# Modulation in column groups, a split input projection, and norms folded into the next modulation

**Trace summary.** One profiled execution on the slowest core, in us unless ns is written; L12 is line 12 of the kernel. 1 busy time (PEld: TensorE's weight loads), 2 busy tenths in 40 slices (PEclk: granted clock), 3 DMA queues, 4 the chain that ended last, 5 costly groups with the idle time before them and its releaser, 6 DMA issues. The chain is left out here.

```text
span 2786.9 us, 30641 instructions
## 1 busy us (share of the span) xinstructions
PE 2249.1 (81%) x10891; PEld 1466.6 (53%) x10891; DVE 1582.3 (57%) x2136; ACT 1240.5 (45%) x1383; POOL 343.7 (12%) x296
## 2 busy tenths in 40 slices
PE   8899978887669339999999519777943999999990
PEld 3455664444348326666666315455732666666660
DVE  0100025554662458888888450278435888888874
ACT  0100022221350337777777430066230777777763
POOL 0000001111100301111111010100012011111111
PEclk9999999898789569999999859899975999999995
DMA  8511122331201369999999631200115999999964
GB/s 288 191 60 58 48 74 91 97 99 48 71 1 31 140 226 389 384 384 384 378 389 390 210 121 52 61 7 1 31 49 182 397 382 386 383 381 384 388 257 147
DMA packets 220653, 560.25 MB, mean 201 GB/s; under 512 B 18378, under 2 KB 104840, under 8 KB 220560
## 3 DMA queue, kind: packets, MB, share of 16 engines
q1 hardware_dynamic: 214420, 538.11, 51.9%
q0 software_dynamic: 6144, 20.98, 3.2%
HBM read 526.12 MB, written 32.94 MB: 201 GB/s over the span
## 5 line engine op out<-in xcount | busy, mean ns | idle before, releaser
L1885 DVE TENSOR_TENSOR low<-raw,high 128x2048 fp32r<-128x2048 f32 x288 | 654.2, 2285 | 60.5 <-ACT high L1811 60.5
L1811 ACT CAST high<-raw 128x2048 fp32r<-128x2048 f32 x288 | 551.2, 1915 | 161.8 <-PE psum L1762 152.1
L1760 PE MATMUL psum<-high,rows_split 128*80 128x512 f32 x1024 | 408.7, 399 | 12.7 <-DVE low L1885 12.7
L1761 PE MATMUL psum<-low,rows_split 128*80 128x512 f32 x1024 | 404.8, 395 | 0.0
L1762 PE MATMUL psum<-high,rows_split 128*80 128x512 f32 x1024 | 401.4, 392 | 0.0
L329 PE MATMUL psum<-area,memory 128*128 128x512 f32 x544 | 278.8, 594 | 4.2 <-SPq L349 1.6
L1885 DVE TENSOR_TENSOR low<-memory,high 128x2048 fp32r<-128x2048 f32 x96 | 219.4, 2286 | 20.2 <-ACT high L1811 20.2
L1811 ACT CAST high<-memory 128x2048 fp32r<-128x2048 f32 x96 | 183.1, 1908 | 70.5 <-PE psum L1762 64.0
L1760 PE MATMUL psum<-high,hid_split 128*80 128x512 f32 x512 | 203.1, 397 | 0.0
L1760 PEld LDWEIGHTS psum<-high,rows_split 128*80 128x80 f32 x1024 | 152.3, 149 | 94.7 <-DVE low L1885 14.6
L1761 PE MATMUL psum<-low,hid_split 128*80 128x512 f32 x512 | 201.4, 393 | 0.0
(11 more groups left out here) (237 smaller groups left out, 3202.3 us busy)
## 6 DMA issues: line engine op xcount, KB each, us to landing
raw<-in_w_exp_gate SPq DMA_DIRECT2D x64, 2048.0 KB, 11.2
raw<-in_w_exp_down SPq DMA_DIRECT2D x48, 2048.0 KB, 11.7
raw<-in_w_exp_up SPq DMA_DIRECT2D x32, 2048.0 KB, 11.7
memory<-in_w_exp_up SPq DMA_DIRECT2D x32, 2048.0 KB, 12.3
memory<-in_w_mod SPq DMA_DIRECT2D x48, 1024.0 KB, 5.2
memory<-in_w_exp_down SPq DMA_DIRECT2D x16, 2048.0 KB, 12.2
memory<-in_w_in_even SPq DMA_DIRECT2D x16, 1024.0 KB, 5.4
y_rows<-area SPq DMA_DIRECT2D x15, 512.0 KB, 2.6
```

Of the source, the lines that this page charges most:

```text
L1760: nc.tensor.matmul(out, x, high[:, c, :], start=(h == 0 and c == 0), stop=False)
L1761: nc.tensor.matmul(out, x, low[:, c, :], start=False, stop=False)
L1811: nc.scalar.copy(dst, raw).then_inc(S["high"], 1)
L1885: nc.vector.tensor_tensor(out, raw, high, ALU.subtract).then_inc(S["low"], 1)
```

**Timings so far.**

| stretch (us) | phase | PE busy | DMA GB/s |
|---|---|---|---|
| 0:105 | modulation of layer 0 | 89.1 | 243 to 352 |
| 105:120 | turn and modulate | 10.7 | 19 |
| 120:400 | input projection of layer 0 (from 118) | 274.6 | 1 to 63 |
| 400:640 | most of the recurrence | 191.8 | 43 to 243 |
| 1000:1560 | experts of layer 0 | 537.9 | 358 to 393 |

**Computes.**

```python
def modulation(cvec, w, b):            # w: 1024 x 6144 in each layer
    m = jnp.einsum('nd,de->ne', jax.nn.silu(cvec), w) + b
    return [t[:, None, :] for t in jnp.split(m, 6, axis=-1)]

for l in range(DEPTH):                 # DEPTH = 2
    mp, ms = modulation(c_ctx[None, :], w_mod[l], b_mod[l]), modulation(c, w_mod[l], b_mod[l])
    hp, hs = yp * (1 + mp[1]) + mp[0], ys * (1 + ms[1]) + ms[0]
    # mixer: p = h @ w_in (1024 x 4096 in layer 0), heads, out = mixed @ w_out
    yp = layer_norm(ALPHA * yp + mp[2] * out_p, ln_g[l, 0], ln_b[l, 0])
    ys = layer_norm(ALPHA * ys + ms[2] * out_s, ln_g[l, 0], ln_b[l, 0])
    hp, hs = yp * (1 + mp[4]) + mp[3], ys * (1 + ms[4]) + ms[3]
    ffp, ffs = (expert_choice_ffn(h, ...) for h in (hp, hs))
    yp = layer_norm(ALPHA * yp + mp[5] * ffp, ln_g[l, 1], ln_b[l, 1])
    ys = layer_norm(ALPHA * ys + ms[5] * ffs, ln_g[l, 1], ln_b[l, 1])
```

**Modification.**

- The modulation of layer 0 is cut into three column groups of 2048. Group 0 (the first mixer's shift and scale) is all that the first phase computes. The other two are computed inside the input projection, one product set after each of the steps 2 to 17. In each product the four 512-column blocks go to four column groups of TensorE, and write partitions 32j and 32j+1 of one PSUM bank. In the recurrence the same form is used with 384 columns, 8 product sets for each head.
- The input projection splits inputs and weights into a high and a low fp32r part and forms three products (high-high, high-low, low-high) with 320 moving columns, twice for each weight block (256 in the token-major part).
- `ln_g` and `ln_b` are folded into the scale and shift of the modulation that follows. The rows themselves are multiplied by `ln_g` and added to `ln_b` in the router phase or the odd projection, on VectorE, and stored there. The norms load their rows tile by tile.

```diff
+def mod_product(k, bank, slot, c, width=512):
+    for j in range(4):
+        last = k.nc.tensor.matmul(bank[32 * j:32 * j + 2, 0:width], k.silu_c[:, c, :], slot[:, width * j:width * (j + 1)],
+                                  start=(c == 0), stop=(c == KC - 1))
+    return last
...
 def phase_modulation(k, a):
...
+            for c in range(KC):
+                pe.wait_ge(landed[c], 16)
+                last = mod_product(k, k.bank(3), slots[c], c)
+            last.then_inc(summed, 1)
...
+def phase_modulate_split(k, l, shift, scale, tag):
...
+                nc.scalar.copy(k.hh[:, c, :], tmp[:, c % 2, :]).then_inc(high, 1)
...
+                nc.vector.tensor_tensor(k.hl[:, c, :], tmp[:, c % 2, :], k.hh[:, c, :], ALU.subtract).then_inc(low, 1)
...
 def phase_project_even(k, a):
...
+            for e in range(24):
...
+                for c in range(KC):
+                    wh, wl = k.wh[u % 2][:, c, cols], k.wl[u % 2][:, c, cols]
+                    for w, x in ((wh, k.hh), (wh, k.hl), (wl, k.hh)):
+                        for part in range(2):
+                            last = nc.tensor.matmul(k.bank(2 * part + e % 2)[:, 0:HALF], w, x[:, c, part * HALF:(part + 1) * HALF],
+                                                    start=(c == 0 and w is wh and x is k.hh),
+                                                    stop=(c == KC - 1 and w is wl))
+                last.then_inc(done, 1)
+                if 2 <= e < 2 + MS:
+                    x = e - 2
+                    pe.wait_ge(m_landed[x % 2], 16 * (x // 2 + 1))
+                    mod_product(k, k.bank(4 + x // KC), slots[x % 2], x % KC).then_inc(m_done, 1)
...
+            for u in range(12, UNITS):
...
+                        for x, w in ((k.hh, wh), (k.hh, wl), (k.hl, wh)):
+                            last = nc.tensor.matmul(k.bank(4 + g % 2)[:, 0:UNIT], x[:, c, tok], w,
...
+                nc.scalar.copy(k.wh[u % 2], raw[u % 2]).then_inc(high, 1)
...
+                nc.vector.tensor_tensor(k.wl[u % 2], raw[u % 2], k.wh[u % 2], ALU.subtract).then_inc(low, 1)
...
 def phase_hgrn(k, a):
...
-    halves_at = {-1: [0, 1, 2, 3], 0: [4], 1: [5], 2: [6], 3: [7], 4: [8], 5: [9], 6: [10], 7: [11]}
+    mod_at = {-1: [0, 1], 0: [2], 1: [3], 2: [4], 3: [5], 4: [6], 5: [7]}
...
-                    for c in range(4 * part, 4 * part + 4):
-                        last = nc.tensor.matmul(k.bank(5)[0:2, 0:UNIT], k.silu_c[:, c, :], k.wst[x % MSLOTS][:, c, :],
-                                                start=(c == 0), stop=(c == KC - 1))
...
+                    mod_product(k, k.bank(5), m_slots[x % MSLOTS], x, MOD_TILE).then_inc(S["m_done"], 1)
...
 def phase_residual_norm(k, a, l, which):
...
-            for t in range(TILES):
-                pool.wait_ge(S["scaled"], t + 1)
-                nc.gpsimd.tensor_tensor(k.y[:, t, :], k.y[:, t, :], ln_b, ALU.add).then_inc(S["ready"], 1)
...
+                nc.vector.tensor_tensor(k.fold_scale, scale, g, ALU.mult)
+                c.link(nc.vector.tensor_tensor(k.fold_shift, scale, b, ALU.mult))
+                c.link(nc.vector.tensor_tensor(k.fold_shift, k.fold_shift, move, ALU.add))
...
 def phase_router(k, a, l):
...
             for t in range(TILES):
-                nc.vector.scalar_tensor_tensor(out=k.y[:, t, :], in0=scale_rows[:, t // LAT_TILES, :], scalar=1.0,
+                nc.vector.tensor_tensor(k.y[:, t, :], k.y[:, t, :], k.g_row, ALU.mult).then_inc(S["multiplied"], 1)
+                dve.wait_ge(S["multiplied"], t + 1)
+                nc.vector.tensor_tensor(k.y[:, t, :], k.y[:, t, :], k.b_row, ALU.add).then_inc(S["affine"], 1)
+                dve.wait_ge(S["affine"], t + 1)
+                nc.vector.scalar_tensor_tensor(out=hb[:, t, :], in0=k.scale_rows[:, t // LAT_TILES, :], scalar=1.0,
                                                in1=k.y[:, t, :], op0=ALU.add, op1=ALU.mult).then_inc(S["scaled"], 1)
+                dve.wait_ge(S["scaled"], t + 1)
+                nc.vector.tensor_tensor(hb[:, t, :], hb[:, t, :], k.shift_rows[:, t // LAT_TILES, :],
+                                        ALU.add).then_inc(S["shifted"], 1)
```

More of the change, by code:

```diff
@@ L95, in h, with g_row, b_row, scale_rows @@
     @property
+    def g_row(self):
+        return self.at(10240, D)
+    @property
+    def b_row(self):
+        return self.at(10240 + D, D)
+    @property
+    def scale_rows(self):
+        return self.at(12288, 2 * D).rearrange("p (g n) -> p g n", g=2)
+    @property
+    def shift_rows(self):
+        return self.at(14336, 2 * D).rearrange("p (g n) -> p g n", g=2)
+    @property
     def h(self):
         return self.at(self.H, 5120).rearrange("p (c n) -> p c n", c=KC)
+    def rounded(self, name, start, columns):
+        place = start + 53200 - AREA if start < AREA else start - AREA
+        return self.nc.alloc_sbuf_tensor_at(name, [P, columns], F32R, offset=self.base + 4 * place)[:, 0:columns]
     def tensor(self, stack, name, columns, dtype=F32):
@@ L183, with mod_slot, mod_block, bias_block @@
 N_IN0, N_OUT, N_IN1 = 16, 4, 6
-BASE_IN0 = MOD_UNITS
-BASE_OUT0 = BASE_IN0 + N_IN0
+BASE_OUT0 = 0
 BASE_IN1 = BASE_OUT0 + N_OUT
 BASE_OUT1 = BASE_IN1 + N_IN1
+GROUP = 2048
+def mod_slot(weight, l, group, c):
+    return weight[l, c * P:(c + 1) * P, group * GROUP:(group + 1) * GROUP]
+def mod_block(tile, j):
+    return tile[32 * j:32 * j + 2]
+def bias_block(a, l, group, j):
+    return bass.AP(tensor=a["b_mod"].tensor, offset=l * 6 * D + group * GROUP + 512 * j, ap=[[0, 2], [1, 512]])
+def mod_product(k, bank, slot, c, width=512):
[3 more added lines that the diff above has]
+    return last
+def mod_columns(k, group, bank):
+    dst = k.mod[0][:, 16 * group:16 * group + 16, :].rearrange("p (j b) g -> p b j g", j=4)
+    return k.nc.vector.tensor_copy(dst, bank.rearrange("p (b j r) -> p b j r", b=4, j=4)[:, :, :, 0:2])
 def phase_modulation(k, a):
     nc = k.nc
-    rows = k.at(k.scr, 128)
-    mrows, bias = k.at(k.RING, 6 * D)[0:2], k.at(k.RING + 6 * D, 6 * D)[0:2]
+    rows, bias, sums = k.at(k.scr, 128), k.at(k.scr + 128, 512), k.at(k.scr + 640, 512)
+    ln_rows = k.at(k.scr + 1152, 128)
+    slots = [k.at(k.RING + GROUP * c, GROUP) for c in range(KC)]
     sc = k.silu_c
@@ L199, in phase_modulation @@
     rows_turned, cols_ready, sc_ready = k.sem("rows_turned"), k.sem("cols_ready"), k.sem("sc_ready")
-    LEAD = WSLOTS
-    bias_in, row_ready, mod_turned, rows_out = (k.sem(n) for n in ("bias_in", "row_ready", "mod_turned", "mod_rows_out"))
+    bias_in, cleared, summed, rows_ready, turned, columns = (
+        k.sem(n) for n in ("mod_bias_in", "mod_cleared", "mod_summed", "mod_rows_ready", "mod_turned", "mod_columns"))
+    landed = [k.sem(f"mod_landed{c}") for c in range(KC)]
+    ln_in, ln_turned = k.sem("ln_rows_in"), k.sem("ln_rows_turned")
+    k.in_landed = [k.sem(f"in_landed{s}") for s in range(2)]
     with nc.Block() as block:
@@ L214, in _ @@
             sp.dma_start(rows[ROW_DG:N_ROWS], a["diff_norm_g"]).then_inc(rows_in, 16)
[L215 to L224, removed]
+            for j, name in enumerate(("ln_g", "ln_b")):
+                sp.dma_start(ln_rows[32 * j:32 * j + 32],
+                             a[name].rearrange("l w (r n) -> (l w r) n", n=P)).then_inc(ln_in, 16)
+            for c in range(KC):
+                sp.dma_start(slots[c], mod_slot(a["w_mod"], 0, 0, c)).then_inc(landed[c], 16)
+            sp.wait_ge(cleared, 1)
+            for j in range(4):
+                sp.dma_start(mod_block(bias, j), bias_block(a, 0, 0, j)).then_inc(bias_in, 16)
             for t in range(LAT_TILES):
@@ L268, in _ @@
[L268 to L274, removed]
@@ new lines, in _, with rounded_inputs @@
+            mod_columns(k, 0, k.bank(0)).then_inc(columns, 1)
+            dve.wait_ge(columns, 1)
+            nc.vector.tensor_scalar(k.mod[0][:, SC1:SC1 + KC, :], k.mod[0][:, SC1:SC1 + KC, :], 1.0, None, ALU.add)
+def rounded_inputs(k):
+    k.hh, k.hl = (k.rounded(n, at, 5120).rearrange("p (c n) -> p c n", c=KC) for n, at in (("h_high", k.MX), ("h_low", k.H)))
+    high, low = (k.rounded(n, at, 4096) for n, at in (("in_high", k.WST + 4096), ("in_low", 20480)))
+    k.wh, k.wl = ([x[:, 2048 * s:2048 * s + 2048].rearrange("p (c n) -> p c n", c=KC) for s in range(2)] for x in (high, low))
@@ new lines, in phase_modulate_split, with _, round_high, subtract @@
+def phase_modulate_split(k, l, shift, scale, tag):
+    nc = k.nc
+    turned, whole, lat_out, ctx_out, high, low = (
+        k.sem(f"{n}_{tag}") for n in ("turned", "whole", "lat_out", "ctx_out", "high", "low"))
+    tmp = k.at(k.scr + 1152, 2 * NT).rearrange("p (b n) -> p b n", b=2)
+    with nc.Block() as block:
+        @block.tensor
+        def _(pe):
+            for c in range(KC):
+                if c >= 2:
+                    pe.wait_ge(lat_out, c - 1)
+                    pe.wait_ge(ctx_out, c - 1)
+                for t in range(LAT_TILES):
```

(192 more changed lines are left out.)

243 lines of the change are left out of this document (127 added, 116 removed).

**Forecast.** The prediction took the kernel to be bound by TensorE up to 900 us. Its terms, 67 - 5 + 40 + 42 + 30 = 174 us saved, led to a forecast of 2615 us, range 2575 to 2660.

**Effect.** Change in run time: -6.4%.

The changed kernel took 2609.26 us (median of 4 runs, 2597.6 to 2631.19), the kernel before 2789.99 us beside it: ratio 0.9362, 95% interval 0.929 to 0.9434. Measured again beside four of the experiments, it took 2599.58 us (2598.81 to 2600.43) against 2791.14 us: ratio 0.9315, interval 0.93 to 0.9331. The profile after has a span of 2629.4 us and comes from the longest run, 2631.19 us.

The account below looks back on a forecast made before the run.

Parts of the forecast that it names:

- First phase: Start of the kernel: 8.4 MB at 301 GB/s takes 28 us, phase ends near 38 us instead of 105, 67 us saved.
- Splitting the turned rows: After the first phase: splitting the turned rows adds about 5 us.
- the first rounding: Input projection: the first rounding costs 4 us, counted within the 235 us for that phase.
- Projection: Input projection: three fp32r passes replace two; 235 us with moved product sets at 0.86 us each, 40 less than 275.
- the risk named for a slower kernel: 128-column fp32r weight loads not hiding: 190 ns more on 1632 instructions, about 2920 us; chance of slower by over 0.2% 0.02.
- Column groups side by side: Modulation product sets: four column groups likely overlap, as the attention's eight instructions take 1.56 us, against 2.58 in series.
- Recurrence: Recurrence: 1.1 us of modulation on the path in each of 32 steps, more at each head's start; 42 us saved.
- Norms: Four norms: tails removed and loads made earlier give 30 us.
- The 8 us for a norm behind an output projection: Norm: the tail from the end of normalising (930.26) to the next phase (939.13) goes, 8 us.
- the term for earlier loads: Norms: earlier loads count within the 30 us for four norms, with no separate size given.
- Router: Router: its four VectorE passes fit beside its logits, roughly even.

**Why the prediction was right in total, and where its terms were off.**

The forecast was 2615 us, in a range of 2575 to 2660; the kernel took 2609.26 us, and 2599.58 us in a second measurement. The sum of the terms was 174 us. The traces give 189.9 us in a run where TensorE's clock came back to full soon in each head of the recurrence, and 157.5 us in one where it stayed at half for up to 40 us. That 2609.26 us lies so near the forecast is in part luck: it is the median of two short runs (2597.6, 2599.13) and two longer ones (2619.39, 2631.19), and in the longest the recurrence gave 35 us less than its term and the norms 38 us more than theirs.

**The main cause.** About half of the 189.9 us is modulation work taken off the path: 73.2 us in the first phase and 42.0 in the recurrence, less the 18.9 us that the moved product sets now take in the projection. Two things carry it. First, the four column blocks of a product run side by side in four column groups of TensorE. With all four sent to one group the kernel took 2694.95 us against 2599.58: 95 us, of which 6.7 lie in the first phase, 39.6 in the projection and 49.7 in the recurrence. Second, two thirds of layer 0's modulation weights are loaded under the projection, where transfers had run at 53 GB/s. With these 16.8 MB loaded in the first phase as well, the rows were turned 39.8 us later. Each was taken out by itself; no run takes out both, so the two numbers can't be added. Behind these stand the four norms, 67.4 us, and the three fp32r products in place of one f32 product: the products of the projection took 279.0 us before and 247.0 now, 18.9 of them modulation sets, so the split saved 50.9 us there and cost 14.8 ahead of it. These last are read from the traces of the two kernels; no run isolates the split.

**First phase, forecast 67 us, measured 73.2.** Right in its mechanism: 8.4 MB at the DMA engines' rate, not TensorE, now set the phase (11.20 us of TensorE work in 20 us at 362 GB/s). The next phase starts at 34.1 us, not 38, and before it started at 107.3, not 105: the 48 small turns and the store with its wait that ended the old phase (from 97.1 us) are down to four turns.

**Splitting the turned rows, forecast 5 us and 4 for the first rounding, measured 14.8 together.** The first rounding took 4.3 us (53.77 to 58.05), as forecast; the size of the splitting was wrong, 10.5 us instead of 5. Each of the eight chunks goes through ScalarE (0.78 and 0.71 us) and VectorE (0.83 us), and a chunk's scaling waits until an earlier chunk's subtraction has freed its buffer. From one chunk's scaling to the next it is 2.35 us (41.11 to 43.46 us), six times over.

**Projection, forecast 235 us with 4 of them for the first rounding, measured 247.0** from the first product to the end of the last token-major one (58.2 to 305.2 us) without the rounding. Two half products of 320 columns start 0.29 us apart, 145 ns each, so the weight loads of 128 columns hide almost entirely; the risk named for a slower kernel, 190 ns of open weight load on each instruction, did not come. The 1152 and 480 instructions took 146 and 118 ns each, 224 us together, inside the bounds forecast (133 to 149 and 107 to 123 ns) but near their upper end. A step with a modulation set takes 8.17 us and one without 6.99, so a set costs 1.18 us where 0.86 were forecast: 5 us over all sixteen. From the first product to the first state update the gain was 33.2 us; 44 were forecast, the 40 and the 4 of rounding that the other term now holds.

**Column groups side by side, forecast as likely because the attention's instructions on two row halves overlap.** Right: 0.83 us for eight instructions of 384 columns, 2.74 us with one group. The Trainium skill, in "TensorEngine Tiling (Array Packing)", section "Theoretical Speedup", gives up to 4 times where a dimension is at most 32. By that rule, the trace agrees: the stationary operand has two columns, and the two durations stand as 1 to 3.3, with the start and tail of the instructions in both.

**Recurrence, forecast 42 us, measured 42.0 in one run and 6.9 in another.** The mechanism was right: a piece of modulation ended 1.1 us behind the update that the chain waits for, now a set ends 0.17 us behind it, and a step takes 3.66 us in place of 4.72. Of the 42.0 us, 37.4 lie in the steps and 4.6 between the heads. What the forecast did not have is the clock. Heads start at a granted clock near 0.50 (1.2 GHz), and in some runs it stays there while the steps go on: 40 us of the last head, with TensorE busy throughout the last 20. That the lighter load on TensorE brought this about fits, since the kernel before scatters less, but no run isolates it. A 512-column pair then takes 2.05 us in place of 1.10. The same kernel had 210.1 us of recurrence in a run with a span of 2597.0 us and 245.2 us in one of 2629.4, and all of the difference lies in the steps of the heads. The kernel before kept to 2787.66 to 2799.83 us in all its runs. The Trainium skill, in "TensorE: Matmul & The Clock Gate", section "What's actually happening", has two levels of this clock, chosen by how busy the array has been. Both levels are in these traces; why one run climbs back soon and another in 40 us no run here shows. With 36 spare products put into the four head starts the clock was up while a head waited (1.00 from 380 to 390 us) and at 0.50 again when its steps began; the kernel took 2603.28 us, with 216.1 us of recurrence.

**Norms, forecast 30 us for four, measured 7.4, 36.4, 8.6 and 15.0.** The 8 us for a norm behind an output projection were right. With the store and its wait put back 2.6 to 2.9 us of each return. The multiplication and the addition behind the last tile are the larger part: before, they ran from 930.30 to 936.04 us.

```profile
930.30 3.32 DVE L1453 TENSOR_TENSOR area<-area 128x1024 f32<-128x1024 f32 x1 [0.18 <-ACT area L1423]
933.70 2.34 POOL L1430 TENSOR_TENSOR area<-area 128x1024 f32<-128x1024 f32 x1 [1.16 <-DVE area L1453]
```

The step that failed is the term for earlier loads: four tails of 8 us already make 32, so within the 30 us the loads stood at nothing. The norm behind the first experts began its work on the rows 33.8 us into the phase, behind four 1 MB weight loads and two whole tensors of 2.6 MB; now it takes 11.1 us. With the weight loads alone put ahead again it is 21.9 us. The queue of transfers before, in a phase that started at 1584.2 us and whose first operation on the rows came at 1618.0:

```profile
1586.01 10.10 SPq L179 DMA_DIRECT2D memory<-in_w_in_odd  x4
1596.16 2.92 SPq L1387 DMA_DIRECT2D memory<-moe_rows  x1
1599.12 1.77 SPq L1388 DMA_DIRECT2D area<-y_rows  x1
```

The wait stood in the trace of before, and the forecast gave no row of that phase. The last norm's 15.0 us were not taken apart by any run.

**Router, forecast even, measured 3.8 and 4.2 us slower.** The step that failed is the overlap: the four VectorE passes over a tile were to fit beside the logits. They take 1.22 us each, and with five tiles they end at 869.7 us, 6.1 us behind the logits (863.6); before, VectorE was 2.0 us behind them. That eats half of what the norm ahead of each router wins.

**What to carry to other kernels.**

When filler work on TensorE is put into a dependent chain, price it by how far it overruns the wait that would have been there anyway, and use column groups when the stationary operand has few columns: one short set then fits into the shadow. The clock of TensorE can stay low in a stretch in one run and not in the next, so read the granted clock of the stretch in several runs before you believe a gain or a loss there. In each phase that starts with loads, look at what is queued ahead of the first tile; here that order was worth 10.8 us in one phase, and the order and the size of the loads together 22.7.

**What was not expected of the hardware.**

With the same code in the recurrence it took 208.5 to 213.0 us in three profiles (two of them with small edits elsewhere) and 245.0 and 245.2 us in two others (one of them with a small edit elsewhere). Whole times of the changed kernel also lie in between (2619.39 us), and that run has no profile. TensorE stayed at half clock for 40 us although it was busy in 18.07 and 20.00 of 20 us. And the VectorE pass of the router that scales a tile of 1024 columns takes 1.22 us now, where it took 2.51 us on average while GpSimd added to the tiles beside it (3.11 us each); the pass also writes to another place now, so GpSimd's share in this is not isolated.
